# Hybrid state-space decoder layer on eight cores: six modulation blocks gathered in one accumulator bank, and a weight wait moved behind two tiles of transposes

## What was changed

The six blocks of modulation columns beside the own scan go into 24 columns of one bank (bank 7), which is held out of the rotation for that stretch, so seven banks rotate there. VectorE no longer reads each block after a scan; it adds the bias to all 24 columns in one instruction, after the eighth scan. A counter that TensorE raises after each block, `adas_read`, tells the loads when a weight buffer is free. Apart from that, TensorE waits for both blocks of the first projection's weights (`wu`) only after the transposes of tiles 0 and 1 of the previous half, in place of ahead of tile 0. What is computed stays the same.

```diff
--- before.py
+++ after.py
@@ -80,6 +80,13 @@
         self.turn = (b + 1) % 8
         self.at[key] = (b, self.uses[b])
         self.uses[b] += 1
+
+
+    def hold(self, b, *key):
+
+        self.at[key] = (b, self.uses[b])
+        self.uses[b] += 1
+        self.skip = b
 
 
 def psum_plan():
@@ -117,6 +124,7 @@
         if j:
             for n2 in range(2):
                 p.claim("uo", j - 1, n2)
+    p.hold(7, "adas")
     p.claim("ugo", 0)
     p.claim("ugo", 1)
     for b in range(2):
@@ -132,9 +140,8 @@
         if b < 6:
             p.claim("so", b + 2, 0)
             p.claim("so", b + 2, 1)
-        for name in s5_ada(b):
-            p.claim(*name)
     p.claim("z", 7)
+    p.skip = None
     for k8 in range(8):
         for half in range(2):
             p.claim("uq", k8, half)
@@ -210,6 +217,8 @@
     kind = name[0]
     if kind == "ada":
         return ("ada",)
+    if name == S5_ADA[-1]:
+        return ("adas",)
     if kind in ("adac", "g1", "g2"):
         return name
     if kind == "wu":
@@ -336,6 +345,7 @@
         permb_rdy = sem("permb_rdy")
         permc_rdy = sem("permc_rdy")
         ada_read = sem("ada_read")
+        adas_read = sem("adas_read")
         crep_rdy = sem("crep_rdy")
         arg_rdy = sem("arg_rdy")
         trig_rdy = sem("trig_rdy")
@@ -621,11 +631,13 @@
                     i.then_inc(bank_full[b], 1)
 
 
-            wu = [weights("wu", 0), weights("wu", 1)]
+            wu = None
             for j in range(9):
                 if j < 8:
                     t.wait_ge(nbf_rdy, j + 1)
                     transposes("trp", j, nbf[j % 2], 2)
+                if j == 1:
+                    wu = [weights("wu", 0), weights("wu", 1)]
                 if j:
                     evicted(t, ("trp", j - 1, 0), ("trp", j - 1, 1))
                     u_rows("up", j - 1, hpT[(j - 1) % 2], wu)
@@ -665,6 +677,7 @@
                     i = t.transpose(out=bb(b)[:, j * 128:(j + 1) * 128], in_=zt[b8 % 2][:, j].rearrange("p q g h -> p (q g h)"), identity=identb[:])
                 i.then_inc(bank_full[b], 1)
 
+            sb_ = claim("adas")
             scan_inputs("o", 0, Uown)
             scan_inputs("o", 1, Uown)
             scan_states("o", 0, to)
@@ -678,7 +691,14 @@
                 if b8 < 6:
                     scan_states("o", b8 + 2, to)
                 for name in s5_ada(b8):
-                    ada_columns(*name)
+                    w = weights(*name)
+                    for m in range(4):
+                        for kc in range(16):
+                            i = t.matmul(fb(sb_)[:, 4 * b8 + m:4 * b8 + m + 1], lhsT=w[:, kc, m * 128:(m + 1) * 128], rhs=crep[:, kc, 0:1], start=(kc == 0), stop=(kc == 15))
+                    if name != S5_ADA[-1]:
+                        i.then_inc(adas_read, 1)
+                    else:
+                        i.then_inc(bank_full[sb_], 1)
             z_transposes(7)
 
             for k8 in range(8):
@@ -1301,9 +1321,10 @@
             settled()
             for b8 in range(8):
                 scan_own(b8)
-                if b8:
-                    for name in s5_ada(b8 - 1):
-                        ada_columns_add(2 + name[1] // 4, name[1] % 4, *name)
+            b = full(v, "adas")
+            n = 4 * len(S5_ADA)
+            flat = lambda a: a.rearrange("p a b -> p (a b)")[:, 0:n]
+            v.tensor_tensor(out=flat(modA[:, 2:4, :]), in0=fb(b)[:, 0:n], in1=flat(bcol[:, 2:4, :]), op=ALU.add).then_inc(bank_free[b], 1)
 
             full(v, "y", 7, 1)
             step(v.memset(pA, 0.0))
@@ -1477,6 +1498,8 @@
                 i, _, before = wat[name]
                 if before == ("ada", 6):
                     g.wait_ge(ada_read, 7)
+                elif before in S5_ADA[:-1]:
+                    g.wait_ge(adas_read, S5_ADA.index(before) + 1)
                 elif before is not None:
                     full(g, *last_group(before))
                 for dst, src in parts:
```

## The computation

```python
mod = (c_act @ w_ada[l] + b_ada[l])[:, None, :]
sh1, sc1, g1, sh2, sc2, g2 = jnp.split(mod, N_MOD, axis=-1)
h = _modulate(x, sh1, sc1)            # layernorm(x) * (1 + sc1) + sh1
# inside the mixer
proj = h @ w_in
u_ssm = proj[..., :SSM_WIDTH]         # first 1024 columns
y_a = _s5_branch(u_ssm, ...)          # linear scan over time, then gelu and a gated projection
...
h = _modulate(x, sh2, sc2)            # second half: needs sh2, sc2, not sooner
```

## Baseline

| | before |
|---|---|
| time, median of 3 runs | 2028.15 us (2028.09 to 2034.96) |
| profiled execution, its own time | 2034.73 us |
| its span, slowest core (core 0) | 2033.2 us |
| spans of the cores | 1999.0 to 2033.2 us |
| TensorE matmul busy | 1752.5 us (86%) |
| VectorE busy | 911.7 us (45%) |
| chain that ended last | TensorE 71%, DMA 13%, VectorE 10%, issue 4% |

### One profiled run, no edit

One profiled execution on the slowest core, in us unless ns is written; L12 is line 12 of the kernel. 1 busy time (PEld: TensorE's weight loads), 2 busy tenths in 40 slices (PEclk: granted clock), 3 DMA queues, 4 the chain that ended last, 5 costly groups with the idle time before them and its releaser, 6 DMA issues.

```text
span 2033.2 us, 25324 instructions; the slowest of 8 cores (1999.0 to 2033.2 us)
## 1 busy us (share of the span) xinstructions
PE 1752.5 (86%) x9769; PEld 843.0 (41%) x9769; DVE 911.7 (45%) x1577; ACT 383.5 (19%) x634; POOL 90.9 (4%) x89
## 2 busy tenths in 40 slices
PE   2228629668899899999998999999999999999995
PEld 2224315344344344444444444444444444444442
DVE  5958685775612112121347465421243113311488
ACT  1046325122311111112113410001100110011111
POOL 0000000000000000000000000000000000000000
PEclk9958759558899899999999999999999999999997
DMA  9993101997569968897836074755554445554712
GB/s 187 177 172 113 62 21 53 122 157 117 82 94 127 144 100 127 127 144 138 199 65 125 5 115 64 110 82 83 83 80 65 67 80 83 83 82 64 145 63 104
DMA packets 158213, 209.03 MB, mean 103 GB/s; under 512 B 2776, under 2 KB 147728, under 8 KB 153360
## 3 DMA queue, kind: packets, MB, share of 16 engines
q0 software_dynamic: 149840, 164.11, 53.8%
q1 hardware_dynamic: 7872, 42.71, 6.3%
q10 hardware_dynamic: 384, 0.59, 0.2%
HBM read 363.11 MB, written 8.39 MB: 183 GB/s over the span
## 4 chain that ended last, share of the span: by engine, by line
PE 71%; DMA 13%; DVE 10%; issue 4%; ACT 1%; DVEq 0%; SPq 0%; POOL 0%; ACTq 0%; POOLq 0%
PE bank L499 47%; PE bank L772 18%; DMA s_arena<-w_in 6%; DMA s_arena<-w_ada 4%; PE bank L742 4%; DMA s_arena<-w_out 1%; DVE s_arena L1209 1%; PE bank L596 1%; DVE s_arena L1461 1%; DVE s_arena L1092 1%; DVE s_arena L1093 1%; DVE s_arena L1424 1%; DVE s_arena L1422 1%; DMA s_arena<-w_ff 1%; DMA s_arena<-ssm_b_re 1%
## 5 line engine op out<-in xcount | busy, mean ns | idle before, releaser
L499 PE MATMUL bank<-s_arena 128*128 128x512 bf16 x4640 | 1025.2, 383 | 61.6 <-ACT s_arena L835 23.4
L499 PEld LDWEIGHTS bank<-s_arena 128*128 128x128 bf16 x4640 | 455.7, 99 | 616.9 <-issue 87.5
L772 PE MATMUL bank<-s_arena 128*128 128x512 bf16 x2048 | 442.7, 379 | 0.0
L772 PEld LDWEIGHTS bank<-s_arena 128*128 128x128 bf16 x2048 | 200.4, 98 | 241.6
L1432 DVE TENSOR_TENSOR s_arena<-s_arena 128x512 bf16<-128x512 bf16 x128 | 54.3, 425 | 337.9 <-ACT s_arena L970 337.6
L970 ACT ACTIVATE s_arena<-bank 128x512 bf16<-128x512 f32 x128 | 76.2, 597 | 681.3 <-PE bank L499 681.3
L1422 DVE TENSOR_TENSOR s_arena<-bank,s_arena 128x512 f32<-128x512 f32 x128 | 88.2, 689 | 193.1 <-PE bank L772 193.0
L922 ACT ACTIVATE s_arena<-bank 128x512 f32<-128x512 f32 x96 | 57.3, 597 | 318.7 <-PE bank L499 318.7
L742 PE MATMUL bank<-s_arena 128*128 128x512 bf16 x512 | 111.5, 379 | 0.7 <-DMA s_arena<-w_out 0.7
L1424 DVE TENSOR_TENSOR s_arena<-s_arena 128x512 f32<-128x512 f32 x128 | 88.6, 692 | 14.0 <-DVE s_arena L1422 0.9
L1366 DVE TENSOR_TENSOR s_arena<-s_arena 128x512 f32<-128x512 f32 x32 | 22.2, 692 | 138.5 <-ACT s_arena L922 138.5
(11 more groups left out here) (163 smaller groups left out, 1144.8 us busy)
## 6 DMA issues: line engine op xcount, KB each, us to landing
s_arena<-w_ff POOLq DMA_DIRECT2D x32, 2048.0 KB, 14.9
s_arena<-w_ada POOLq DMA_DIRECT2D x24, 2048.0 KB, 24.8
s_arena<-w_in POOLq DMA_DIRECT2D x12, 2048.0 KB, 23.5
s_arena<-x_own SPq DMA_DIRECT2D x16, 1024.0 KB, 6.8
s_arena<-x_prev SPq DMA_DIRECT2D x8, 1024.0 KB, 9.9
s_arena<-w_out POOLq DMA_DIRECT2D x4, 2048.0 KB, 23.6
out<-s_arena SPq DMA_DIRECT2D x8, 1024.0 KB, 3.9
s_arena<-w_glu_val POOLq DMA_DIRECT2D x4, 1024.0 KB, 21.8
```

The costliest lines, as they stand in the source:

```text
L499: i = t.matmul(fb(b)[:, 0:cols], lhsT=lhs(kc), rhs=rhs(kc), start=(kc == 0), stop=(kc == n - 1))
L772: i = t.matmul(fb(b), lhsT=aT[:, f, j * 128:(j + 1) * 128], rhs=w[:, f, :], start=(f == 0), stop=(f == 15))
```

## On the chip

Change in run time: -0.49%.

| | before | after |
|---|---|---|
| median of all 11 executions | 2032.08 us | 2024.23 us |
| mean of the executions compared | 2032.8 us (11) | 2022.9 us (8) |
| ratio, 95% interval | | 0.9951 (0.9928 to 0.9974) |
| profiled execution, its own time | 2034.73 us | 2021.44 us |
| spans of the cores in it | 1999.0 to 2033.2 us | 1990.1 to 2019.9 us |

The account below looks back on a forecast made before the run. Both changed stretches were taken to wait for weights before they wait for TensorE. Gains of 4 us (previous half's start) and 4.2 us (own scan's end) sum to 8.2 us, so 2020 us, range 2014 to 2027.

Parts of the forecast that it names:

- 4.0 us at the start of the previous half: Previous half's start: transposes and eviction fit into the 15.40 us weight wait; up to 4.4 us, less about half a microsecond.
- 4.2 us at the end of the own scan: Own scan's end: eighth scan done before the last products, 5.4 us, cut to 4.2 us by the next projection's weights.
- A change within 0.5%: Whole kernel: time within 0.5% of before, chance 0.64; faster by over 0.5% needs 10.1 us, chance 0.3; slower 0.06.
- That most of VectorE's 18.4 us of waits would not come back: Own scan: TensorE itself waits for each block's weights in order, so the sixth block still ends near 456.05.
- The deduction for the next projection's weights: Own scan's end: weights land at about 466.5 against a wish of 467.7, slowed a little; 5.4 us becomes 4.2 us.
- The lead of the moved weight wait: Previous half's start: up to 4.4 us go away and the gain should last; 4 us counted.
- the input rows fetched sooner: Previous half's start: rows of x for later tiles fetched while weights still land, costing about half a microsecond.

## Afterwards

### Why the prediction was right, and where its terms were off

The forecast was 2020 us, some 8.2 us below the 2028.15 us it started from: 4.0 us at the start of the previous half, where two tiles' transposes move into the wait for the first projection's weights, and 4.2 us at the end of the own scan, where the eighth scan no longer stands behind the sixth modulation block. A change within 0.5% was held the likeliest. The change gave a ratio of 0.9951 (0.9928 to 0.9974), so within 0.5% by very little, and 0.9967 (0.9948 to 0.9986) when timed again. The direction and both mechanisms hold; the sum holds partly by luck, since its two terms erred in opposite ways.

**The main cause.** Most of the gain is the eighth scan of the own half, which no longer waits behind the sixth modulation block. From the end of that block's products to the start of the next projection the kernel before took 16.8 us and the changed one takes 11.2 (medians of the cores): 5.7 us, with or without the other part of the change. Before, TensorE stood idle for 5.52 us ahead of the last products until that scan was done; after, it starts them without a wait. With the modulation blocks gathered in one bank alone the kernel took 0.9976 of the time before (0.9959 to 0.9994), 4.9 us. Moving a single addition of 0.16 us on VectorE behind the eighth scan, with no shared bank, gave 0.9976 as well (0.9962 to 0.9991).

**That most of VectorE's 18.4 us of waits would not come back** was right. Those six waits are gone, and the time from the own projection's end to the sixth block's end is still 95 to 96 us on the median core. TensorE waits in order for each block's weights, 22.9 us before and 23.9 after, and half of VectorE's waiting turns up as a wait for the products that feed its scans, 12.7 us where it was 3.2. With the six blocks left out, loads and products, the stretch from the own projection's end to the next projection fell from 107.0 us to 94.8: the blocks pace this stage after the change, and VectorE's scans do not. That it is their loads rather than their products is likely from TensorE's 23.9 us of waiting for them, but no run took away the loads alone.

**The deduction for the next projection's weights was wrong.** The prediction put the freed eighth scan at 5.4 us and took 1.2 us off, because the next projection's weights would land only about when they are wanted and the gated projection's load, sent sooner, would slow them. The fear was a near thing: on core 4 of the changed kernel the load of the next projection's first weights was sent at 437.9 us and took 23.9 us, and the projection started at 464.3. But they held TensorE up on only one core of eight, by 0.98 us; on the others the next projection follows the last transposes with no wait, or 0.22 us of issue, and so it does on all eight cores when the change was profiled again. The term is 5.7 us, not 4.2.

**The lead of the moved weight wait was over-estimated.** Predicted were 4.0 of a full 4.4 us, the time of two tiles' transposes and the eviction of the first result behind the weights' landing. They did hide in the wait, as said. But the kernels with the moved wait start the first group at 157.5 to 158.5 us (median of cores, no input tile held), those without it at 161.0 to 161.3: 3.0 us, and 2.8 us where the own projection ends. The term that was mis-sized is the input rows fetched sooner. The prediction named them and gave them half a microsecond; the weights landed about 1.5 us later. Holding one 1 MB input tile back until the weights had landed brought the first group to 155.8 us, against 157.5 for the change on the same chip. Counted from the sending of the first weight block, both blocks landed after 36.3 to 36.5 us without the moved wait, 37.4 to 38.6 with it, and 35.9 with the tile held. The Trainium skill's page "DMA: Bandwidth & Descriptors", in the section "Issuing engines are not separate DMA queues", says that transfers issued by different engines run on the same 16 DMA engines and interleave. The trace agrees: in the 11 us before the weights land, the input queue's packets took 41.4% of the 16 engines' time beside the weights' 66.6% on one core of the changed kernel (the times of packets overlap, so the shares can add to more than 100%), where the kernel before had 30.6% beside 59.1%.

**How much of that lead reaches the end.** With the weight wait moved alone the kernel took 0.9996 of the time before (0.9985 to 1.0008), so between 3 us faster and 2 us slower, though the own scan began 2.2 us sooner. Averaged over all eight cores in place of the slowest, the spans of the same executions are 2.1 us shorter than the kernel before's (1.1 to 3.0): on an average core most of the lead reaches the end. Whether the slowest core, which sets the time, keeps as much of it stays open. In that run's profile the next projection started 1.7 us earlier; one profile for each kernel, with cores that differ by several microseconds, cannot say whether the loads of the own scan took the rest or the cores' spread did.

**The sum.** 5.7 and 2.8 us make 8.5, near the predicted 8.2: one term too small by 1.5 us and one too large by 1.2 cancelled, and that is luck. Both measurements of the change, 10 us (5 to 15) and 6.7 us (3 to 11), hold it.

### What to carry to other kernels

Where one engine waits for another that itself waits for a load, as here, taking the first wait away returned only what lay behind the last load; look for the work that stands after that load and could have stood ahead of it, and move the smallest instruction that lets it. Here the list of waits named 18.4 us, taking all of them away returned about 5, and moving one addition of 0.16 us on VectorE returned as much within the intervals. And when work is pulled into a wait for a load, see which other loads that work releases: they run beside the one that is waited for.

### What the runs showed of the hardware that was not expected

The cores come in pairs (0 and 1, 2 and 3, and so on) of which one ends 16 to 30 us after the other in these profiles, with the same program. In the kernel after, the slower core of each pair waits 12.5 to 15.2 us for projection weights between 480 and 960 us, the faster at most 0.7 us. The slower is the one whose own projection ended later, if only by 0.2 us, in 31 of the 32 pairs of the eight profiles. The Trainium skill's page "HBM Reference", in the section "Specifications (TRN2)", says: "The two NeuronCores of a domain share its bandwidth." The trace fits that, but no run here left one core of a pair idle, and why the share falls to the earlier core is not shown. The time of the kernel is that of its slowest core, so a lead counts in it only where the later core of a pair has it too.
